# Two blocks in split fp32r: the four matmuls of a weight tile row issued as 512, 512, 256, 256 columns

## The diff under test

Per weight tile row the two 512-column matmuls (j = 0, then j = 1) are issued first, and the two 256-column ones (j = 0, then j = 1) behind them. Operands, banks, start and stop flags, and the waits and signals around them are as before.

```diff
             for n, kt in enumerate(tiles):
                 w = split[:, slot, b0 + n]
                 start, stop = first and n == 0, last and n == len(tiles) - 1
+                stay, move = (w, op[:, kt]) if form == "features" else (op[:, kt], w)
                 for j in range(2):
-                    bank, js = 2 * s + j, slice(j * P, j * P + P)
-                    if form == "features":
-                        stay_hi, stay_lo, move = w[:, 0, js], w[:, 1, js], op[:, kt]
-                    else:
-                        stay_hi, stay_lo, move = op[:, kt, 0, js], op[:, kt, 1, js], w
-                    MM(ps[:, bank, :], stay_hi, move, start=start, stop=False, skip_group_check=True)
-                    ins = MM(ps[:, bank, 0:TOK], stay_lo, move[:, 0, :], start=False, stop=stop, skip_group_check=True)
+                    MM(ps[:, 2 * s + j, :], stay[:, 0, j * P:j * P + P], move, start=start, stop=False, skip_group_check=True)
+                for j in range(2):
+                    ins = MM(ps[:, 2 * s + j, 0:TOK], stay[:, 1, j * P:j * P + P], move[:, 0, :], start=False, stop=stop, skip_group_check=True)
             return ins
```

## The program it belongs to

```python
def first_block(x, ...):
    u = rmsnorm(h, g_mix_pre[i]);  proj = u @ w_in[i]          # 2048 x 10240
    ...                                                        # moba and diff attention on 256 tokens
    ya = oa @ w_br_moba[i];  yb = ob @ w_br_diff[i]
    mixed = sigmoid(ga) * ya + sigmoid(gb) * yb
    h = h + rmsnorm(mixed @ w_out[i], g_mix_post[i])
    ff = square(relu(rmsnorm(h) @ w_up[i])) @ w_down[i]        # 2048 x 8192 x 2048
    h = h + rmsnorm(ff, g_mlp_post[i])
    h = h + rmsnorm((p[i] @ w_ple_proj[i]) * sigmoid(rmsnorm(h) @ w_ple_gate[i]), g_ple_post[i])

def second_block(x, ...):
    z = rms_norm(x) @ w_in[i]                                  # 2048 x 7184
    ...                                                        # chunked mLSTM and forgetting attention
    x = x + concat(ha, hb) @ w_out[i]
    a, g = split(rms_norm(x) @ w_up[i])                        # 2048 x 11264
    x = x + (gelu(causal_dwconv(a)) * g) @ w_down[i]           # 5632 x 2048
    x = x + sigmoid(rms_norm(x) @ w_ple_gate[i]) * (p[i] @ w_ple_proj[i])
```

## The kernel as it stood

| | kernel before |
|---|---|
| median of 3 runs | 2920.16 us |
| the profiled execution's own time | 2925.14 us |
| its span, core 0 | 2923.3 us |
| mean granted TensorE clock | 0.987 |
| PE busy | 2832.4 us (97%), 15969 matmuls |
| PEld busy | 2451.9 us (84%), 15969 loads |
| DVE busy | 1952.9 us (67%) |
| ACT busy | 1425.3 us (49%) |
| HBM traffic | 174 GB/s over the span |

### Profiler output for the unedited kernel

The page is one execution under the profiler, slowest core; times in us unless marked ns, Lnnn a source line. Parts: engine busy times, 40 slices in busy tenths (PEclk is TensorE's granted clock), DMA queues, the critical chain, the costliest instruction groups (busy, mean ns, idle before and its releaser), DMA issues.

```text
span 2923.3 us, 43834 instructions
## 1 busy us (share of the span) xinstructions
PE 2832.4 (97%) x15969; PEld 2451.9 (84%) x15969; DVE 1952.9 (67%) x2287; ACT 1425.3 (49%) x1757; POOL 180.5 (6%) x136
## 2 busy tenths in 40 slices
PE   7999999998999999999887999999999999999998
PEld 6888888886888888888776888778888888888877
DVE  6676766667656656566688566766777567667885
ACT  5555554444444444444454545554544444444564
POOL 2000000011000000001212000002100000000210
PEclk9999999999999999999999999999999999999999
DMA  6555546564655556555544355445565555656553
GB/s 216 173 172 171 174 162 192 182 190 126 189 185 183 191 179 194 186 184 185 163 139 122 116 184 161 153 150 187 176 195 190 189 182 191 195 179 201 165 180 130
DMA packets 499727, 510.29 MB, mean 175 GB/s; under 512 B 8586, under 2 KB 496288, under 8 KB 499648
## 3 DMA queue, kind: packets, MB, share of 16 engines
q1 hardware_dynamic: 498576, 508.39, 54.6%
q0 software_dynamic: 1072, 0.83, 0.2%
HBM read 507.09 MB, written 2.10 MB: 174 GB/s over the span
## 4 chain that ended last, share of the span: by engine, by line
PE 90%; DVE 5%; ACT 2%; issue 2%; DMA 0%; POOL 0%; DVEq 0%; SPq 0%; ACTq 0%
PE ps L1620 57%; PE ps L1621 29%; DVE split L981 2%; DVE E L1465 1%; ACT split L539 1%; PE pw L1720 1%; DMA raw<-in_w_in 0%; DVE G L1046 0%; PE pw L1656 0%; ACT X L563 0%; POOL G L431 0%; PE pw L1721 0%; PE pw L1715 0%; DVE X L1012 0%; DVE h L1037 0%
## 5 line engine op out<-in xcount | busy, mean ns | idle before, releaser
L1620 PE MATMUL ps<-X,split 128*128 128x512 f32 x7168 | 2539.0, 399 | 45.9 <-issue 32.0
L1621 PE MATMUL ps<-X,split 128*128 128x256 f32 x7168 | 2011.7, 281 | 0.0
L1620 PEld LDWEIGHTS ps<-X,split 128*128 128x128 f32 x7168 | 1353.6, 189 | 376.1 <-issue 38.3
L981 DVE TENSOR_TENSOR split<-raw,split 128x1024 fp32r<-128x1024 f32 x968 | 1199.0, 1261 | 528.6 <-ACT split L539 521.4
L1621 PEld LDWEIGHTS ps<-X,split 128*128 128x128 f32 x7168 | 1359.1, 190 | 0.8
L539 ACT ACTIVATE split<-raw 128x1024 fp32r<-128x1024 f32 x968 | 1008.6, 1055 | 689.6 <-PE ps L1621 687.0
L545 ACT ACTIVATE cross<-ps 128x512 f32<-128x512 f32 x252 | 150.4, 597 | 411.1 <-PE ps L1621 411.0
L1620 PE MATMUL ps<-split,X 128*128 128x512 f32 x512 | 185.4, 405 | 0.0
L1621 PE MATMUL ps<-split,X 128*128 128x256 f32 x512 | 144.7, 283 | 0.0
L994 DVE TENSOR_TENSOR t<-ps,cross 128x512 f32<-128x512 f32 x90 | 62.2, 691 | 110.4 <-ACT cross L545 110.4
L1620 PEld LDWEIGHTS ps<-split,X 128*128 128x128 f32 x512 | 97.3, 190 | 25.0 <-issue 2.0
(11 more groups left out here) (245 smaller groups left out, 1096.5 us busy)
## 6 DMA issues: line engine op xcount, KB each, us to landing
raw<-in_w_up SPq DMA_DIRECT2D x152, 1024.0 KB, 5.7
raw<-in_w_in SPq DMA_DIRECT2D x136, 1024.0 KB, 5.2
raw<-in_w_down SPq DMA_DIRECT2D x96, 1024.0 KB, 5.4
raw<-in_w_out SPq DMA_DIRECT2D x32, 1024.0 KB, 5.3
raw<-in_w_ple_gate SPq DMA_DIRECT2D x32, 1024.0 KB, 5.4
raw<-in_w_down SPq DMA_DIRECT2D x16, 768.0 KB, 4.5
raw<-in_w_br_moba SPq DMA_DIRECT2D x8, 1024.0 KB, 5.4
raw<-in_w_br_diff SPq DMA_DIRECT2D x8, 1024.0 KB, 5.4
```

What stands on the lines that cost most here:

```text
L981: TT(split[:, k % RING, :, 1, :], raw[:, (k // 2) % RING, HALF * (k % 2):HALF * (k % 2) + HALF, :], split[:, k % RING, :, 0, :], ALU.subtr ...
L1620: MM(ps[:, bank, :], stay_hi, move, start=start, stop=False, skip_group_check=True)
L1621: ins = MM(ps[:, bank, 0:TOK], stay_lo, move[:, 0, :], start=False, stop=stop, skip_group_check=True)
```

## Expected

TensorE's matmuls on ps bound the kernel: 7,680 pairs at 0.35 us make about 2,700 of 2,920 us. With each row's steps still summing to 0.70 us, nothing moves: 2,918 us predicted, range 2,800 to 2,950.

## Timing with the edit

The edit hardly moved the run time (-0.47%).

The changed kernel takes 2907.49 us (median of 9 runs, 2904.85 to 2911.87) against 2920.3 us (9 runs, 2913.82 to 2938.53): a ratio of 0.9953, 95% interval 0.9934 to 0.9972. It is faster by 12.8 us, and its runs lie within 7 us of each other where those of before spread over 25.

The account below looks back on a forecast made before the run.

Parts of the forecast that it names:

- That a step depends only on the matmul that it starts with: TensorE's matmuls on ps: reordering leaves a tile row at 0.24 + 0.24 + 0.11 + 0.11 = 0.70 us; taken as likeliest.
- That 0.35 us a pair times 7,680 pairs is about 2,700 us: TensorE's steady stream on ps: 0.24 us plus 0.11 us a pair makes about 2,700 of the 2,920 us.
- The rival, that 0.027 us of each 512 belong to the change to the 256 in the same bank: 512-to-256 steps on ps: half or all 7,680 saved, 104 to 207 us; faster by over 0.5% had chance 0.33.
- The slower side: 256 behind 256: weight swap with 0.107 us of cover, 3,840 steps, 3,024 us; slower by over 0.5% had chance 0.18.
- That weight loading does not set the steps: TensorE's weight loads: with 16 stationary columns instead of 128, fifteen pairs took 5.3 us, again 0.35 us each.
- That the signal to ScalarE still hangs on the last matmul: End of a row's matmuls: first bank finished 0.11 us earlier, but eviction and buffers come free as before.

Follow-up runs that it names:

- the first experiments: Four edits: first row of each unit reordered (2922.54 us), changed kernel with 256s swapped (2907.13), alternating with each 256 in the other bank (2932.13), four 512s then four 256s (2923.65).

## Review

### Why the prediction was right in its number and wrong in its main step

The forecast was 2,918 us with 2,800 to 2,950 as its range and no real change as the likeliest case. The time was 2907.49 us, 0.47% faster: inside the range, and inside the half per cent that counted as the same, though with an interval (0.66% to 0.28% faster) that reaches past it. The direction is clear of noise; "faster by over half a per cent" had a third of the chances, "no more than that either way" nearly half. That the time stayed within half a per cent was luck in part: it hung on how the kernel before shared its time between two rhythms, which the forecast did not know of. As an estimate from the row times below, a kernel before that ran in the long one throughout would have gained 10 ns x 3,840 rows = 38 us (1.3%), and one in the short one throughout would have lost 13 us.

- **The main cause.** With matmuls of 512 and 256 columns alternating (a pair; a weight tile row is two pairs), TensorE ran in one of two steady rhythms, 353.3 ns a pair or 346.7 ns, at the same full granted clock and with nothing waited for. In the profile before, 57% of the stall-free work was in the long one. With the order 512, 512, 256, 256 a tile row took 696.7 ns nearly everywhere (408 of 411 stretches), 10 ns less than the long rhythm's 706.7 and 3.4 ns more than the short one's 693.3. The sum, (0.57 x 10 - 0.43 x 3.4) x 3,840 rows, is 16 us of the 18.5 us between the profiles. From 720 to 1320 us, where the old order was in the long rhythm, the time per matmul fell from 176.8 to 174.3 ns; from 2080 to 2700 us, where it was in the short one, it rose from 173.2 to 174.1 ns.
- **That a step depends only on the matmul that it starts with, so that the row's sum stays 0.70 us.** This step failed. It took 0.24 and 0.11 us from one place, 1,000 us into the kernel, and held them for a property of the two matmuls. The same two steps mostly take 0.230 to 0.241 and 0.112 to 0.120 us in the same program. With only the first row of each unit (one in 16) reordered, the 15 rows behind it changed rhythm each time, from short to long and at the next unit back, in all 149 cases in which two units followed each other without a wait; the kernel took 2922.54 us. So a step also depends on what came before it, many matmuls back.
- **That 0.35 us a pair times 7,680 pairs is about 2,700 us** held to within what such rounding can give, but 0.35 hid the whole effect: 0.3467 and 0.3533 both round to it, and the difference is 51 us over all pairs.
- **The rival, that 0.027 us of each 512 belong to the change to the 256 in the same bank.** It fell. With every 256 in another bank than the 512 ahead of it, lengths alternating, the kernel took 2932.13 us, with pairs of 0.353 us; with every change of length kept in one bank in the new order it took 2907.13, like the change itself.
- **A cost per change of length**, which would explain the sign of the result, fell too: four 512s and then four 256s, with half as many changes again, took 2923.65 us.
- **The slower side, that a 256 behind a 256 costs 0.027 us more for want of cover for its weights**, did not come: that step took 0.113 to 0.116 us, no more than 256 to 512.
- **That weight loading does not set the steps** was argued from 16 pairs with 16 stationary columns instead of 128, and their 0.35 us a pair. The timeline of the kernel before has the first and the last of their 512s:

```profile
1602.43 0.40 PE L1858 MATMUL pw<-X,gate_split 128*16 128x512 f32 x1 [0.56 <-ACT rn L557]
...
1607.68 0.40 PE L1858 MATMUL pw<-X,gate_split 128*16 128x512 f32 x1
```

That is 5.25 us for 15 pairs, 0.350 each: neither the long nor the short rhythm, but between them, so a load of an eighth of the columns did not bring a pair below the 0.347 us of the short one. These pairs also stay in one bank, and no run changed the loads alone, so what the loads do to the rhythm is not shown. The Trainium skill, page "TensorE: Matmul & The Clock Gate", section "Back-to-back issue gap", gives N / 2.4 + 2.5 ns as the gap of an isolated matmul at the full clock. By it a pair would take, as an estimate, 216 + 109 = 325 ns. The traces have 347 to 353 in the stream, so here the measurement stands; of the 22 to 28 ns that are left, 7 depend on the rhythm.
- **That the signal to ScalarE still hangs on the last matmul, so that the waits stay,** held: 45.9 and 44.9 us of idle time before the 512s. The first bank is finished one 256 ahead of the row's end in the new order, where it was a 512 and a 256 ahead in the old one, so later than before and not earlier; with the signal on the last matmul nothing hangs on it.
- **The size of the effect depends on the run.** The kernel before, profiled once more, had only 31% of its stall-free work in the long rhythm and took 2907.87 us, as fast as the change. Over 31 runs beside the first experiments it took 2903.59 to 2940.46 us; the kernels with one rhythm stayed within 4 us (the change with its 256s swapped) to 10 us (alternation with the other bank), and the one in which a reordered row turns the rhythm over at each unit within 7 us. The change removes a spread as much as it removes time. That the whole spread comes from the shares of the rhythms is argued from two profiles, not shown.
- **The new order only where the old one was long.** With the new order up to the second block's feed-forward part and the old one from there on, the kernel took 2904.08 us, ratio 0.996 with an interval of 0.9944 to 0.9976, against 0.9953 for the full change. Its trace has 3579 matmuls from 2080 to 2700 us and the full change 3562, but as a whole the two can't be told apart.
- **Open.** What in TensorE holds a rhythm, why one row or a wait picks the long one, and why the new order has only one. An order that stayed short throughout would, as an estimate from the rows, give 2920.3 - (701.0 - 693.3) x 3,840 ns = 2,891 us; none was tried.

### What to carry to other kernels

When a stream of matmuls is dense and still some per cent over its columns (here 693 to 707 ns a row for 640 ns of columns at 2.4 GHz), count matmuls per window in several long stretches of the profile before taking a step's length as fixed: the same sequence can settle into rhythms that differ by 2%. A change of order is then worth what it does to the share of each rhythm, not a price per step, and it should be compared over many runs, since the old order's time moves from run to run. Where an order that is fast in one stretch is slow in another, it can be put only where it gains; here that gave 2904.08 us for 2907.49, a difference that the runs do not show to be real.

### What the runs showed of the hardware that was not expected

- TensorE's steady time for one and the same alternation of 512 and 256 columns took two values, 353.3 and 346.7 ns a pair, at a granted clock of 1.00 (2.4 GHz), each held for over 600 us, through many semaphore waits that were already met.
- Two executions of one program differed in which stretches were slow: 3380 and 3437 matmuls in the 600 us from 720 to 1320 us, with spans of 2923.3 and 2906.1 us.
- One tile row of 16 in the order 512, 512, 256, 256 flipped the rhythm of the alternating rows behind it each time: in 149 of 149 cases two units in a row without a wait had different rhythms.
- Grouping equal lengths is not better the further it goes: a row took 701.0 ns (697.6 in a second profile) on average alternating, 696.8 ns in twos and 701.4 ns in fours.
- A weight load's record grows with its columns at 0.84 ns each: 94 to 95 ns for 16 and 189 for 128. The Trainium skill, page "TensorE: Matmul & The Clock Gate", section "LDWEIGHTS (loading the stationary operand)", gives columns / 1.2 ns: by its slope, 0.83 ns a column, the trace agrees, but the records are some 82 ns longer than it at either size, and there the measurement stands. The 16-column pairs took 0.350 us and the 128-column ones 0.347 to 0.353, so eight times the columns in a load did not show in the time of a pair.
